# An encoder layer on eight cores: x loaded turned, row roots applied at the product banks, positions folded ahead of their DFT, splits placed by table, chunk slots freed in pairs

### What does this kernel compute?

```python
D, SEQ, HEADS, HD, D_FF, PLE = 1024, 1024, 8, 64, 2816, 256   # all float32
h = rmsnorm(x, g_mix);  u = h @ w_in            # columns: fourier | q | k | v, 1024 each
u_f: 8 groups of 128 channels;  y_f = real(fftn(u_f over positions and group channels, ortho)) @ w_fourier_out
q, k: 8 heads x 2 x 64;  v: 8 heads x 128
a_c = softmax(q_c k_c^T / 8 - slope_h |qpos - kpos|),  c = 0, 1
o = rmsnorm((a_0 - lam a_1) v, g_subln) * 0.8;  y_a = o @ w_attn_out
g_F, g_A = sigmoid(h @ w_branch_gate + b_branch_gate)
x = x + (g_F * y_f + g_A * y_a) @ w_o
h2 = rmsnorm(x, g_ffn);  x = x + (silu(h2 @ w_ffn_gate) * (h2 @ w_ffn_up)) @ w_ffn_down
h3 = rmsnorm(x, g_ple);  x = x + sigmoid(h3 @ w_ple_gate) * (p @ w_ple_proj)
return rmsnorm(x, g_final)
```

### What does the change do?

- x arrives transposed from the host (`x_turned`) and is scaled by the gain of each channel while it is split; the row roots (inverse rms) are applied later, to what comes out of the banks: to v, to k (by a row of roots spread over the partitions with matmuls by ones), to q and to the gates. The 64 transposes of x are gone. x arrives a second time by rows, for the norms and for the position sums.
- The position sums fold token t with token t + 512 (added or subtracted by the core's parity, with the ratio of the two roots), so 4 tiles are summed in place of 8. The channel fold is replaced by an indexed layout `turned`.
- The keys of heads 0 and 1 are interleaved by channel tile, and their first two weight chunks and x tiles come in halves; 18 matmuls on zeros run ahead. Three of the four parts of V of the first pair move ahead of Q, the fourth ahead of CH, and G 2 moves from the second pair to the first.
- Half of U (4 chunks) is multiplied whole in float32, one matmul in place of three, and its chunks aren't split.
- The splits of chunks are placed by two tables (`HIGHS`, `LOWS`) in place of one rule; slots go to the chunk whose holder is used up first; 7 late slots in place of 6, four of them freed pair by pair as parts of V are done.
- Keys and queries are kept unstacked (`k_hi`, `k_lo`, `q_hi`, `q_lo`); a score is six pairs of 64-row matmuls in place of four 128-row and four 64-row ones.
- The last half of the last gate goes in two quarters of the width, and y is stored in four pieces.

```diff
-SCORE_SLOTS = 2
-MORE_SLOTS = 6
+SCORE_SLOTS = 3
+WARMING = 18
+MORE_SLOTS = 7
...
+    if kind == "H":
+        return column_chunks("w_in", 2 * D + P * c, P)
...
-X_IN_CHUNK = (6, 7, 8, 9)
...
     def unit(kind, c):
         return [(kind, c, n) for n in range(parts(kind))]
-    out = [("K", 0, 1), ("PS", 4), ("PS", 5), ("K", 1, 1), ("PS", 6), ("PS", 7)]
-    out += [("Q", 0, 0), ("AT", 0), ("AT", 1), ("Q", 0, 1), ("U", 0, 0), ("QT", 0), ("U", 0, 1)]
-    out += unit("U", 1) + [("UT", 0), ("Q", 1, 0), ("UT", 1), ("Q", 1, 1)]
-    out += [("G", 0, 0), ("QT", 1), ("G", 0, 1), ("CH", 0)]
+    out = [("Q", 0, 0), ("AT", 0), ("AT", 1), ("Q", 0, 1), ("U", 0, 0), ("QT", 0), ("U", 0, 1)]
+    out += unit("U", 1) + [("UT", 0), ("Q", 1, 0), ("Q", 1, 1), ("UT", 1)]
+    out += [("G", 0, 0), ("QT", 1), ("G", 0, 1), ("V", 0, 3), ("CH", 0)]
     out += unit("G", 1) + unit("F", 0) + [("S", 0)] + unit("F", 1)
     for p in range(PAIRS):
         a, b = 2 * p, 2 * p + 1
-        out += [("V", p, 0), ("T", a, 0), ("S", b), ("T", a, 1), ("V", p, 1), ("V", p, 2)]
+        if p == 0:
+            out += [("G", 2, 0), ("T", a, 0), ("S", b), ("T", a, 1), ("G", 2, 1)]
+        else:
+            out += [("V", p, 0), ("T", a, 0), ("S", b), ("T", a, 1), ("V", p, 1), ("V", p, 2)]
         if p < PAIRS - 1:
-            out += [("V", p, 3)] + (unit("G", 2) if p == 1 else [])
+            out += [("V", p, 3)] if p else []
             out += [("K", a + 2, 0), ("PV", a), ("T", b, 0), ("OS", a), ("K", a + 2, 1), ("ON", a), ("T", b, 1),
                     ("K", b + 2, 0), ("S", a + 2), ("PV", b), ("OS", b), ("K", b + 2, 1), ("ON", b)]
         else:
-            out += [("oT", 0), ("V", p, 3), ("A", 0, 0), ("PV", a), ("T", b, 0), ("OS", a), ("A", 0, 1), ("ON", a),
-                    ("T", b, 1), ("A", 1, 0), ("PV", b), ("OS", b), ("G", 3, 0), ("ON", b)]
+            out += [("oT", 0), ("V", p, 3), ("A", 0, 0), ("PV", a), ("T", b, 0), ("T", b, 1), ("OS", a), ("A", 0, 1),
+                    ("ON", a), ("A", 1, 0), ("PV", b), ("OS", b), ("G", 3, 0), ("ON", b)]
...
-    return out + [("PG", 0, 0), ("PG", 1, 0), ("PG", 0, 1), ("PG", 1, 1)]
+    return out + [("PG", 0, 0), ("PG", 0, 1), ("PG", 1, 0), ("PG", 1, 1), ("PG", 2, 0)]
...
-def slot(j):
-    if j < WIDER:
-        return (j - WIDER) % RAW_SLOTS
-    return (j - WIDER + RAW_SLOTS) % (RAW_SLOTS + MORE_SLOTS)
+            at = min(held, key=lambda r: ENDS[held[r]])
+            free = ENDS[held[at]]
+        held[at] = j
+        slots.append(at)
+        frees.append(free)
+    return slots, frees
+WHOLE = range(FIRST["U", 0, 0], FIRST["U", 0, 0] + 4)
...
+LAST_POINT = {"K": 2, "S": 3}
+HIGHS = {
+    "turned": (2, 2, 2, 2), "squares": (2, 4, 4, 4, 4, 4, 4, 4), "roots": (4, 5, 5, 5, 6), ("Q", 0, 0): (6, 8),
+    ("AT", 0): (8, 8), ("AT", 1): (8, 8), ("Q", 0, 1): (13, 13), ("U", 0, 0): (13, 13), ("QT", 0): (13, 16),
+    ("U", 0, 1): (16, 17), ("U", 1, 0): (17, 17), ("U", 1, 1): (17, 19), ("UT", 0): (20, 20),
...
+LOWS = {
+    "turned": (2, 2, 2, 4), "folds": (4, 4, 4), "roots": (5, 5, 5, 6, 6), ("Q", 0, 0): (7, 8), ("AT", 0): (8, 8),
+    ("AT", 1): (8, 8), ("Q", 0, 1): (8, 8), ("U", 0, 0): (8, 13), ("QT", 0): (13, 13), ("U", 0, 1): (14, 15),
...
-                elif j in X_IN_CHUNK:
-                    sp.wait_ge(xs_lod, TT - len(X_IN_CHUNK) + X_IN_CHUNK.index(j) + 1)
+                    dead = (j - WIDER - SCORE_SLOTS) // 2
+                    sp.wait_ge(*product_done(("V", PAIRS - 1, 1 + dead)))
                 else:
...
+            def load_part(j, n):
+                done = part_in[j] if n == 0 else raw_in[j]
+                sp.dma_start(w_raw[j][:, half(n)], stream[j][:, half(n)]).then_inc(done, 16)
+            def load_turned(k):
+                sp.dma_start(x_raw[k], x_turned[k]).then_inc(x_turn_in[k], 16)
+            def load_pairs(m):
+                sp.wait_ge(h_los, m + 1)
+                sp.dma_start(x_tiles[m][:], x_pairs[m]).then_inc(x_in[m], 16)
...
+            sp.dma_start(x_first[:], x_first_in).then_inc(x_turn_in[0], 16)
+            for j in range(2):
+                load_part(j, 0)
+            for k in range(1, 4):
+                load_turned(k)
+            for j in range(2):
+                load_part(j, 1)
+            for k in range(4, KT):
+                load_turned(k)
+            load_pairs(0)
+            load_pairs(1)
+            load_chunk(2)
+            load_chunk(3)
+            load_pairs(2)
+            load_pairs(3)
+            sp.dma_start(packed[:], packed_in).then_inc(packed_ld, 16)
+            for m in range(4, TT):
+                load_pairs(m)
+            sp.dma_start(pos_raw[:], pos_in).then_inc(pos_ld, 16)
+            load_chunk(4)
+            load_chunk(5)
             sp.dma_start(gain_mix[:], g_mix.to_broadcast([P, D])).then_inc(gain_in, 16)
-            sp.dma_start(ident[:], ident_in).then_inc(ident_ld, 16)
-            for t in range(2, TT):
...
+            for q in (2, 0, 3, 1):
+                sp.wait_ge(y_done[q // 2], q % 2 + 1)
+                sp.dma_start(out[:, quarter(q)], y[:, quarter(q)]).then_inc(out_stored, 16)
+            sp.wait_ge(out_stored, 64)
...
+            for b in range(2):
+                pair = slice(2 * b, 2 * b + 2)
+                pool.wait_ge(x_sq, 4 * b + 4)
+                stepped(nc.gpsimd.tensor_scalar(by_pair(x_width[:], b), by_pair(x_mean[:], b), EPS, None, ALU.add))
+                nc.gpsimd.tensor_tensor(by_pair(x_root[:], b), by_pair(x_width[:], b), by_pair(neg_halves[:], b),
+                                        ALU.pow).then_inc(roots_made, 1)
+                pool.wait_ge(roots_made, b + 1)
+                stepped(nc.gpsimd.tensor_tensor(signed[:, pair], x_width[:, pair], halves[:, pair], ALU.pow))
+                pool.wait_ge(packed_ld, 16)
+                stepped(nc.gpsimd.tensor_tensor(signed[:, pair], signed[:, pair], sign[:, 0:2], ALU.mult))
+                nc.gpsimd.tensor_tensor(ratio[:, pair], signed[:, pair], by_pair(x_root[:])[:, 1, pair], ALU.mult)\
+                    .then_inc(ratios_made, 1)
             pool.wait_ge(sub_in, 16)
...
+            def turned_hi(k):
+                act.wait_ge(x_turn_in[k], 16)
+                nc.scalar.activation(h_hi[:, :, k, :], tiles(x_raw[k]), ACT.Copy, scale=gain_dims[:, k:k + 1])\
+                    .then_inc(h_his, 1)
+            def folded_high(j):
+                act.wait_ge(fold_done, j + 1)
+                nc.scalar.copy(folded_hi[j][:], x_tiles[2 * j][:]).then_inc(folded_his, 1)
...
+            def turned_lo(k):
+                dve.wait_ge(h_his, k + 1)
+                nc.vector.scalar_tensor_tensor(h_lo[:, :, k, :], tiles(x_raw[k]), gain_dims[:, k:k + 1],
+                                               h_hi[:, :, k, :].bitcast(F32), ALU.mult, ALU.subtract).then_inc(h_los, 1)
+            def fold_pair(j):
+                dve.wait_ge(ratios_made, j // 2 + 1)
+                nc.vector.scalar_tensor_tensor(x_tiles[2 * j][:], x_tiles[2 * j + 1][:], ratio[:, j:j + 1],
+                                               x_tiles[2 * j][:], ALU.mult, ALU.add).then_inc(fold_done, 1)
+            def folded_low(j):
+                dve.wait_ge(folded_his, j + 1)
+                lo_part(folded_lo[j][:], x_tiles[2 * j][:], folded_hi[j][:]).then_inc(folded_los, 1)
+            def roots_on_diagonal(b):
+                dve.wait_ge(roots_made, b + 1)
+                hi, lo = by_pair(root_parts[:, 0, :], b), by_pair(root_parts[:, 1, :], b)
+                nc.vector.tensor_copy(hi, by_pair(x_root[:], b)).then_inc(roots_split, 1)
+                dve.wait_ge(roots_split, 2 * b + 1)
+                lo_part(lo, by_pair(x_root[:], b), hi).then_inc(roots_split, 1)
+                dve.wait_ge(roots_split, 2 * b + 2)
+                dve.wait_ge(packed_ld, 16)
+                for part, root in enumerate((hi, lo)):
+                    dst = diag[:, part, :, :].rearrange("p (e j) c -> p e j c", e=2)[:, :, 2 * b:2 * b + 2, :]
+                    nc.vector.tensor_tensor(dst, ident.unsqueeze(1).unsqueeze(1).broadcast_to([P, 2, 2, P]),
+                                            root.bitcast(F32).unsqueeze(3).broadcast_to([P, 2, 2, P]), ALU.mult)\
+                        .then_inc(diag_done, 1)
...
+            def scale_keys(c, n, src, done):
+                nc.vector.tensor_tensor(k_scaled[c % 2][:, half(n)], src, root_row[:, half(n)], ALU.mult)\
+                    .then_inc(done, 1)
+            def keys_lo(c, n):
+                dve.wait_ge(k_his, 2 * c + n + 1)
+                lo_part(k_lo[c % 2][:, half(n)], k_scaled[c % 2][:, half(n)], k_hi[c % 2][:, half(n)])\
...
+            def whole_columns(s, out_ap, a):
+                for q in range(COUNT[s]):
+                    j = FIRST[s] + q
+                    pe.wait_ge(raw_in[SLOT[j]], 16 * slot_loads(j))
+                    for i in range(2):
+                        k = 2 * (COUNT[s] * s[2] + q) + i
```

(230 more changed lines are left out.)

745 lines of the change are left out of this document (398 added, 347 removed), and 86 rows, old and new, of tables (HIGHS, LOWS, ORDER).

### What did one profiled run look like?

One profiled execution on the slowest core, in us unless ns is written; L12 is line 12 of the kernel. 1 busy time (PEld: TensorE's weight loads), 2 busy tenths in 40 slices (PEclk: granted clock), 3 DMA queues, 4 the chain that ended last, 5 costly groups with the idle time before them and its releaser, 6 DMA issues.

```text
span 479.3 us, 6442 instructions; the slowest of 8 cores (473.9 to 479.3 us)
## 1 busy us (share of the span) xinstructions
PE 439.4 (92%) x2428; PEld 373.1 (78%) x2428; DVE 326.7 (68%) x401; ACT 270.9 (57%) x371; POOL 48.3 (10%) x58
## 2 busy tenths in 40 slices
PE   0699999599999999999999999999879999999893
PEld 0587878477799878988789879896658888888782
DVE  0789498998843455364553445535898999889895
ACT  2786578678622444154441434334767978776683
POOL 1399600300000000000000000001000000000000
PEclk9989999989999999999999999999999999999998
DMA  8950499949703101081010311649998999999941
GB/s 177 335 199 13 135 309 338 335 160 271 266 1 88 46 1 44 1 257 52 1 44 1 89 44 45 177 120 315 335 351 252 333 338 343 317 326 348 344 150 44
DMA packets 25518, 88.01 MB, mean 184 GB/s; under 512 B 3600, under 2 KB 4112, under 8 KB 25488
## 3 DMA queue, kind: packets, MB, share of 16 engines
q1 hardware_dynamic: 25488, 87.60, 57.0%
HBM read 87.07 MB, written 0.52 MB: 183 GB/s over the span
## 4 chain that ended last, share of the span: by engine, by line
PE 71%; DVE 15%; DMA 6%; ACT 3%; issue 3%; POOL 1%; SPq 0%; POOLq 0%; ACTq 0%; DVEq 0%
PE banks L969 62%; DVE w_lo L749 9%; PE banks L995 4%; DMA w_raw<-in_stream_dram 4%; PE banks L1129 3%; DMA x_tile<-in_x_dram 2%; ACT w_hi L601 1%; PE banks L1104 1%; PE banks L1107 1%; POOL w_lo L543 0%; DVE probs L864 0%; DVE wt_lo L749 0%; ACT q L661 0%; DVE k L770 0%; DVE q_lo L749 0%
## 5 line engine op out<-in xcount | busy, mean ns | idle before, releaser
L749 DVE TENSOR_TENSOR w_lo<-w_raw,w_hi 128x1024 fp32r<-128x1024 f32 x146 | 175.0, 1245 | 17.0 <-ACT w_hi L601 16.2
L601 ACT CAST w_hi<-w_raw 128x1024 fp32r<-128x1024 f32 x148 | 148.7, 1051 | 16.0 <-DMA w_raw<-in_stream_dram 9.7
L969 PE MATMUL banks<-w_hi,h_hi 128*128 128x256 f32 (+1 forms) x304 | 92.8, 305 | 0.2 <-DVE k L770 0.2
L969 PE MATMUL banks<-w_lo,h_hi 128*128 128x256 f32 (+1 forms) x304 | 91.8, 302 | 0.0
L969 PE MATMUL banks<-w_hi,h_lo 128*128 128x256 f32 (+1 forms) x304 | 91.6, 301 | 0.0
L969 PEld LDWEIGHTS banks<-w_hi,h_hi 128*128 128x128 f32 x304 | 58.5, 192 | 2.5 <-DVE k L770 0.6
L969 PEld LDWEIGHTS banks<-w_hi,h_lo 128*128 128x128 f32 x304 | 58.5, 193 | 2.1
L969 PEld LDWEIGHTS banks<-w_lo,h_hi 128*128 128x128 f32 x304 | 58.6, 193 | 1.9
L969 PE MATMUL banks<-h_hi,w_hi 128*128 128x512 f32 x128 | 51.4, 401 | 2.6 <-POOL w_lo L543 2.1
L969 PE MATMUL banks<-h_lo,w_hi 128*128 128x512 f32 x128 | 50.6, 396 | 0.0
L969 PE MATMUL banks<-h_hi,w_lo 128*128 128x512 f32 x128 | 50.5, 395 | 0.0
(11 more groups left out here) (188 smaller groups left out, 718.1 us busy)
## 6 DMA issues: line engine op xcount, KB each, us to landing
w_raw<-in_stream_dram SPq DMA_DIRECT2D x148, 512.0 KB, 8.9
x_tile<-in_x_dram SPq DMA_DIRECT2D x8, 512.0 KB, 12.6
gain_mix<-in_g_mix_dram SPq DMA_DIRECT2D x1, 512.0 KB, 9.7
pos_raw<-const_pos_dram SPq DMA_DIRECT2D x1, 512.0 KB, 14.9
distance<-const_distance_dram SPq DMA_DIRECT2D x1, 512.0 KB, 7.1
gate_f<-in_b_branch_gate_dram SPq DMA_DIRECT2D x1, 512.0 KB, 7.9
gate_a<-in_b_branch_gate_dram SPq DMA_DIRECT2D x1, 512.0 KB, 8.0
x_own<-in_x_dram SPq DMA_DIRECT2D x1, 512.0 KB, 5.6
```

The costliest lines, as they stand in the source:

```text
L601: nc.scalar.copy(w_hi_buf[i % HI_SLOTS][:], w_raw[slot(i)][:]).then_inc(w_hi, 1)
L749: return nc.vector.tensor_tensor(dst, src, hi.bitcast(F32), ALU.subtract)
L969: ins = nc.tensor.matmul(out_ap, a, b, start=first and q == 0, stop=last and q == 2)
```

### How fast was the old version?

| what | value |
|---|---|
| time, median of 3 runs | 483.16 us (481.16 to 497.15) |
| span of the profiled execution, slowest of 8 cores (its own time) | 479.3 us (the cores: 473.9 to 479.3) |
| TensorE matmul busy | 439.4 us, 92%, 2428 matmuls |
| VectorE, ScalarE, GpSimd busy | 326.7, 270.9, 48.3 us |
| DMA | 88.01 MB, mean 184 GB/s |
| TensorE in 0 to 12 us; 12 to 24 us | 0.00 us; 7.25 us busy |
| TensorE in 84 to 96 us | 6.70 of 12 us busy |
| DMA in 12:24, 36:48, 60:72, 72:84 us | 336, 12, 308, 340 GB/s |
| TensorE, DMA in 340:360 us | 15.56 of 20 us; 349 GB/s |
| TensorE, DMA in 380:400 us | 20.00 of 20 us; 343 GB/s |
| last matmul starts; first store of y is issued | 471.01; 476.06 us |
| scores, `k2` by `q_lo` (64 rows): mean of one | 493 ns |

### Did it help?

The edit saved 8.0% of the run time.

The changed kernel takes 444.13 us (median of 4 runs, 443.25 to 458.98) against 482.51 us of the kernel before beside it (481.16 to 497.15): ratio 0.9201, 95% interval 0.9167 to 0.9235, so 38.4 us less.

What follows compares the result with a forecast made beforehand. TensorE was taken to bound nearly all of the kernel; head -24.6, middle -3.4 and +2, attention -2, late stage and end -4 sum to -32 us, with 6 us taken back for waits: 457 us, range 447 to 470.

Steps and rivals of the forecast that it cites:

- reserve of 6 us: Added back to the sum for waits of the new serial chain and for DMA limiting Q to F after the shorter head.
- middle: Between head and attention: most of the 4.9 us q_nat wait goes, whole U costs +1.5 us, less filler before transposes +2 us.
- late stage: After attention, with the end: earlier slots give 3 us at DMA 340 GB/s, the split last gate 1 us.
- The head: Up to Q: counted TensorE work plus gaps starts Q near 56 us, a gain of 24.6 us with V counted.
- allowance of 2 us for gaps: In the head's sum: 2 us of TensorE gaps around the roots before Q starts.
- Attention: In the scores: if 64-row pairs overlap, six cost less than the 2 us of before, -2 us over eight heads.
- The strongest way to the other side: Doubled x delays chunks and roots, its 12 us paid in full, DMA holds Q to F; about 494 us; slower given 0.02.
- Its other half: In the scores, within the slower case: 64-row matmuls run singly, 12 at 0.22 against 2.0 us, +5 us.

### Why was the prediction wrong?

The forecast was 457 us with a range of 447 to 470; measured are 444.13 us. The direction was right, with 26 us forecast and 38.4 us measured, and the range was missed by 3 us. The step that failed most is the reserve of 6 us that was added back for new waits; behind it come a middle that gained 5 us more than forecast, and a late stage whose reason was wrong.

**The main cause.** TensorE is the limit nearly everywhere, and the change takes both its work and its waits away, most of it ahead of Q, the own queries: 64 transposes of x and 24 matmuls of the position sums are gone, and the first key starts at 8.6 us where the first transpose started at 12.8. With the three parts of V that moved ahead counted on both sides, Q starts 21.8 us earlier, of 38.3 us in all. By the steps in the traces 4.2 us of it are the earlier start, 5.5 us the sums (24 x 0.228) and about 10 us the transposes (an estimate: 32 at 0.21 us and 32 at 0.11); these shares were not tried apart. That the start reaches the end is shown by the kernel after whose keys wait until all of x is split: its first key starts 16.7 us later and it takes 15.7 us more. The second condition is the placement of the splits by table: with the old rule put back behind the head, the kernel after takes 12.7 us more by its ratio to the kernel before, and 19.8 us more by mean spans (458.8 against 439.0, the former from two cores only). The full gain is there only with both.

**The head: right mechanism, 3 us too large.** The forecast was 24.6 us from counts times the steps of 0.228 and 0.120 us; measured are 21.8. The allowance of 2 us for gaps was too small: the waits are 1.7 us for the roots, 1.0 us for the position table and 0.4 us for V, 3.1 us in all, the keys take 22.7 us for 21.9, and they start at 8.55 us where 8 was put down.

**The reserve of 6 us: the step that failed most.** It stood for waits of the new serial chain (squares, roots, rows of roots, folds) and for DMA that would limit Q to F once the head is shorter. Of the chain came the 3.1 us just named, of which the head's own sum held 2, so 1.1 of the 6 us. Of the DMA limit nothing came: TensorE is busy 59.76 of 60 us from 60 to 120 us, while DMA moves 300 GB/s. The prediction put the two tables, by which the splits of chunks are placed, at nothing, and they keep such waits away: under the old rule about 6 us are lost between the two halves of the first Q, and 7.3 us between F and the keys of heads 2 and 3.

**The middle: 6.4 us in place of 1.4.** Forecast were 4.9 us of the wait behind the fold less 1.5 us for U whole, and 2 us of a new wait ahead of the first transposes of probabilities. That wait is 0.2 us. Whole U cost 1.4 us, as forecast: its 8 float32 matmuls take 3.43 + 3.44 = 6.87 us for 5.47 of 24 fp32r ones. The wait behind the fold did go, but not by order: in the kernel before, putting the queries ahead of the fold turned 4.9 us at `q_nat`, the scaled queries, into 5.4 us ahead of the channel DFT (ratio 1.0014). The wait was not the fold's alone either: behind the fold's last operation came two splits, 4.51 us long, and one of them took 3.38 us in place of 1.22, beside a 128x1024 subtraction of GpSimd. The change drops the six VectorE operations of the fold and that subtraction, places the splits by table, and puts a part of V, 5.75 us of TensorE's work, ahead of the DFT; which of these does it was not tried apart. By the traces the rest of the middle is a wait of 0.7 us for U that is gone, the first score (0.5 us), and the low clock behind the long wait (0.86 in 96:108 us before, 1.00 after), at most 0.14 x 12 = 1.7 us as an estimate.

**Attention: right reason, half the size.** Forecast were 2 us from overlapping pairs of 64-row matmuls; a score went from 2.07 to 1.59 us, which is 0.48 x 8 = 3.8 us. The stage from the end of F to A, with seven of the eight scores, gained 3.1 us. Six pairs of 64-row matmuls take six steps because the two row halves work at the same time: with the six of one half written before the six of the other, a score takes 2.17 us and the kernel 5.4 us more. Before, a score alternated between full-row and half-row matmuls and took 2.07 us where the eight steps alone would be 1.8 and overlapping pairs 1.4. The Trainium skill's page "TensorEngine Tiling (Array Packing)", under "Key Properties", says that changing the tiling mode drains TensorE and that tiles operate independently; by that rule, the trace agrees, with a step of 0.43 us after each half-row pair before and 0.23 us between pairs after.

**Late stage and end: 4 us forecast, 7.0 measured, and the reason was wrong.** The prediction put 3 us down to earlier slots. With the slots freed together, as before, the kernel takes 0.8 us more, no more than the means resolve. The old rule for the splits costs 4.4 us between A and FG, the first step of the feed-forward part, and brings back the stalls of 1.6 and 1.4 us that the kernel before has at the same matmuls. VectorE did not get more room there: it was busy 18.76 of 20 us from 340 to 360 us before and 19.20 of 20 us from 308 to 328 us after, with TensorE at 15.56 and 19.27 us. It is the order: before, five splits (5.76 us) stood ahead of the low part that TensorE waited for, and after, two (2.35 us). That seven late slots in place of six are part of it was not tried apart. Between FG and the last gate 1.5 us more came in, where before had a wait of 1.6 us for the last low part of the gated values. The last gate in quarters and the four stores gave 0.7 us for 1.

**The strongest way to the other side** needed DMA to bind the head, with the 12 us of the second x paid in full. DMA is at 292 to 333 GB/s from 12 to 48 us and the 4 MB more do fill it, but they run beside 22.7 us of keys and 11.5 us of V. The whole of that path would need TensorE to have nothing to do meanwhile. Its other half, 64-row matmuls that run singly, did not come either: pairs share one step of 0.23 us.

### What carries over to other kernels?

Where one engine is busy all the time, count its instructions by the distance between starts and add up; what is left over is how well the other engines are kept out of its way. That can be worth nearly as much as the work removed: splits placed by the old rule cost this kernel 13 to 20 us, where the shorter head gave 21.8. Place side work, here the splits of weights, after the short operations on which the limiting engine waits and not in front of them. Before an operation is blamed for a wait, look at all that its engine does between it and the awaited result, and at what waits for its own result: moving it may only move the wait.

### What did the runs show of the hardware that was not expected?

- Matmuls on different row halves do not keep the order of the program among each other: in a score written as six on rows 0 to 63 and then six on rows 64 to 127, the first of the second six started at 110.63 us, right behind the third of the first six (110.62) and ahead of its other three, and a score took 2.17 us for 12 x 0.23 = 2.8.
- Idle time of TensorE costs twice. With 16.7 us of idle ahead of the keys the granted clock was 0.50 (1.2 GHz) in 12:24 us and 0.70 in 24:36 us, and 96 matmuls took 24.7 us for 22.7 in the kernel after. The Trainium skill's page "TensorE: Matmul & The Clock Gate", under "What's actually happening", calls the throttled state the default that activity releases; the trace agrees as far as these two stretches go.
- Once useful matmuls start at 8 us, matmuls on zeros ahead of them buy nothing: 438.7 us without 17 of the 18, 439.0 with them.
- A VectorE instruction can take more than twice its time beside a large one of GpSimd. In the kernel before, a split of 128x1024 took 3.38 us beside a 128x1024 subtraction of GpSimd (2.52 us), for 1.22 otherwise, on each of the 8 cores, and three of the eight normalizations of x took 2.73 to 3.35 us beside such subtractions, for 1.29. VectorE's 128x512 operations that read banks took their usual 0.68 us beside them. In the kernel after GpSimd has no such subtraction, and no VectorE instruction takes over 1.5 us. The two were not tried apart.
- A whole float32 matmul 128x512 took 0.86 us (6.87 over 8) for 0.68 us of three fp32r ones, and each is two records in the trace (x16 for 8). The three-way split is therefore worth only a fifth of TensorE's time on such a product here, and a chunk that is not split saves 1.05 us of ScalarE and 1.20 us of VectorE.
